# Five mixer steps of the second tile ahead of the first stage, norm parameters spread by TensorE, and a last group of four rows in three parts

## The diff under test

Steps 1 and 2 of tile 1's mixer are put between steps 22 and 23 of tile 0's, steps 3 and 4 between the queries of heads 0 to 2, and step 5 into slot 0 of the first stage; the first stage then does steps 6 to 23 in its slots 1 to 23. The broadcast loads of the norm parameters are replaced by one load of all eight rows into eight partitions, from which a TensorE matmul with one column of the identity, repeated, spreads a row over 128 partitions, in two halves, and ScalarE copies them out of PSUM. The last group of four rows of the last head is done as two rows, one and one. The diff, cut; the three engines' parts follow in the order TensorE, ScalarE, VectorE.

```diff
-            17: ("gate_r1",), 18: ("br_a0", "br_a1"), 19: ("br_r0",), 20: ("br_r1",), 21: ("mix0",),
-            22: ("mix1",) if t else ("mix1", "keys"), 23: ("x1T0", "x1T1")}[step]
-
-
-
-QUERY_AT = {3: 3, 6: 4, 11: 5, 15: 6, 19: 7, 24: 8, 25: 9, 30: 10}
-SCORE_AT = {4: 3, 7: 4, 12: 5, 16: 6, 20: 7, 25: 8, 26: 9, 31: 10}
+            17: ("gate_r1",), 18: ("br_a0", "br_a1"), 19: ("br_r0",), 20: ("br_r1", "n1g0", "n1g1"),
+            21: ("n1b0", "n1b1", "mix0"), 22: ("mix1",) if t else ("mix1", "keys"), 23: ("x1T0", "x1T1"),
+            24: ("n2g0", "n2g1", "n2b0", "n2b1")}[step]
...
+def step_at(stage, slot):
+
+    if stage + 1 == TILES:
+        return None
+    if slot == 27:
+        return 24
+    if stage:
+        return slot if slot in range(1, 24) else None
+    return {0: 5, **{1 + i * 22 // 17: 6 + i for i in range(18)}}.get(slot)
...
+QUERY_AT = {1: 3, 6: 4, 11: 5, 15: 6, 19: 7, 24: 8, 25: 9, 30: 10}
+SCORE_AT = {2: 3, 7: 4, 12: 5, 16: 6, 20: 7, 25: 8, 26: 9, 31: 10}
...
-    for step in MIX_STEPS:
+    for step in range(1, 23):
         mix(0, step)
-    query(0)
-    query(1)
-    fills.extend((("s", 0), ("s", 1)))
-    query(2)
-    fills.append(("s", 2))
+    mix(1, 1)
+    mix(1, 2)
+    mix(0, 23)
+    for h in range(3):
+        query(h)
+        fills.append(("s", h))
+        if h < 2:
+            mix(1, 3 + h)
     for stage in range(TILES):
         for slot in range(SLOTS):
             if slot in SCORE_AT and here(stage, SCORE_AT[slot]):
                 fills.append(("s", stage * PH + SCORE_AT[slot]))
             if slot in QUERY_AT and here(stage, QUERY_AT[slot]):
                 query(stage * PH + QUERY_AT[slot])
-            if slot in MIX_STEPS and stage + 1 < TILES:
-                mix(stage + 1, slot)
+            if step_at(stage, slot):
+                mix(stage + 1, step_at(stage, slot))
...
+def parts(head, g):
+
+    first = g * GROUP
+    if (head, g) == (HEADS - 1, N_GROUP - 1):
+        return (first, first + 2), (first + 2, first + 3), (first + 3, first + 4)
+    return ((first, first + GROUP),)
...
+            def norm_row(i, name, layer):
+
+                row = 4 * layer + ("n1g", "n1b", "n2g", "n2b").index(name)
+                for hf in range(2):
+                    bank = start((i, f"{name}{hf}"))
+                    pe.matmul(bank, ident[0:4 * DEPTH, row:row + 1].to_broadcast([4 * DEPTH, P]),
+                              norms_sb[:, hf * BLK:(hf + 1) * BLK], start=True, stop=True
+                              ).then_inc(full((i, f"{name}{hf}")), 1)
...
+                pe.wait_ge(norms_in, 16)
+                norm_row(i, "n1g", i // NT)
+                yield
+                norm_row(i, "n1b", i // NT)
                 wait_used(pe, (i, "br_r1"))
                 by_rows(i, "mix0", mergedT)
...
+                yield
+                norm_row(i, "n2g", (i - 1) // NT)
+                norm_row(i, "n2b", (i - 1) // NT)
...
-            for _ in mixer(0):
-                pass
-            query(0)
-            query(1)
-            score(0)
-            score(1)
-            query(2)
-            score(2)
+            first, mix = mixer(0), mixer(1)
+            for step in range(1, 23):
+                next(first)
+            next(mix)
+            next(mix)
+            next(first)
+            for h in range(3):
+                query(h)
+                score(h)
+                if h < 2:
+                    next(mix)
             pe.wait_ge(tables_in, 16)
             for stage in range(TILES):
-                mix = mixer(stage + 1) if stage + 1 < TILES else iter(())
+                if stage and stage + 1 < TILES:
+                    mix = mixer(stage + 1)
                 for slot in range(SLOTS):
                     if slot in SCORE_AT and here(stage, SCORE_AT[slot]):
                         score(stage * PH + SCORE_AT[slot])
                     if slot in QUERY_AT and here(stage, QUERY_AT[slot]):
                         query(stage * PH + QUERY_AT[slot])
-                    if slot in MIX_STEPS:
+                    if step_at(stage, slot):
                         next(mix, None)
...
-            def norm_parameters(*prms):
-                for n, prm in enumerate(prms):
-                    act.dma_start(lnp[:, n, :], prm.partition_broadcast(P)).then_inc(lnp_in, 16)
+            def norm_row(i, name):
+                n = "gb".index(name[-1])
+                for hf in range(2):
+                    copy(lnp[:, n, hf * BLK:(hf + 1) * BLK], wait_full(act, (i, f"{name}{hf}")), (i, f"{name}{hf}"))
...
+                wait_used(act, (i, "br_a1"))
+                norm_row(i, "n1g")
+                yield
                 wait_used(act, (i, "br_r1"))
-                norm_parameters(ln1_g[i // NT], ln1_b[i // NT])
-                yield
+                norm_row(i, "n1b")
...
-                if i:
-                    act.wait_ge(ln1_done, i + 1)
-                    norm_parameters(ln2_g[(i - 1) // NT], ln2_b[(i - 1) // NT])
+                yield
+                act.wait_ge(ln1_done, i + 1)
+                norm_row(i, "n2g")
+                norm_row(i, "n2b")
...
-            def tanh_of(head, g):
-                cols = slice(g * GROUP, (g + 1) * GROUP)
-                act.wait_ge(pre_done, head * N_GROUP + g + 1)
+            def tanh_of(head, first, end):
+                cols = slice(first, end)
+                act.wait_ge(pre_done, PART_NO[(head, first)] + 1)
                 act.activation(hth[:, cols], hx[:, cols], ACT.Tanh, scale=GELU_C).then_inc(tanh_done, 1)
 
-            def diagonals(head, g):
...
+            act.dma_start(norms_sb[:, :], norms).then_inc(norms_in, 16)
+            first, mix = mixer(0), mixer(1)
+            for step in range(1, 23):
+                next(first)
+            next(mix)
+            next(mix)
+            next(first)
             query_out(0)
+            scores_out(0)
+            next(mix)
             query_out(1)
-            scores_out(0)
             scores_out(1)
+            final_exp(0)
+            next(mix)
             query_out(2)
             scores_out(2)
...
-                    tanh_of(head, g)
-                    diagonals(head, g)
-                    if slot in MIX_STEPS:
+                    for part in parts(head, g):
+                        tanh_of(head, *part)
+                        diagonals(head, *part)
+                    if step_at(stage, slot):
...
-                dve.wait_ge(lnp_in, lnp_count(i, 0))
+                wait_used(dve, (i, "n1g1"))
+                wait_used(dve, (i, "n1b1"))
                 normalise(xs[:, t, :], xs[:, t, :], ln1_done)
+                yield
...
-            for _ in mixer(0):
-                pass
+            first, mix = mixer(0), mixer(1)
+            for step in range(1, 23):
+                next(first)
+            next(mix)
+            next(mix)
             for quarter in range(4):
                 select(0, quarter)
+            next(mix)
             select(1, 0)
             select(1, 1)
             gates(0)
+            next(mix)
...
-                    dots(head, g)
-                    before_tanh(head, g)
-                    weights(head, g)
+                    for part in parts(head, g):
+                        dots(head, *part)
+                        before_tanh(head, *part)
+                        weights(head, *part)
...
-                  w=weight_pieces(*weights))
+                  w=weight_pieces(*weights),
+                  norms=np.stack([inputs[n] for n in ("ln1_g", "ln1_b", "ln2_g", "ln2_b")], 1).reshape(-1, D))
```

More of the change, by code:

```diff
@@ L57 @@
               22: (("mix1", 0), ("mix1", 1))}
-MIX_STEPS = range(1, 24)
 def mix_fills(t, step):
@@ L110, in plan @@
                 query(stage * PH + QUERY_AT[slot])
-            if slot in MIX_STEPS and stage + 1 < TILES:
-                mix(stage + 1, slot)
+            if step_at(stage, slot):
+                mix(stage + 1, step_at(stage, slot))
     return pieces, fills
+def parts(head, g):
[3 more added lines that the diff above has]
+    return ((first, first + GROUP),)
+PARTS = [(h, first) for h in range(HEADS) for g in range(N_GROUP) for first, _ in parts(h, g)]
+PART_NO = {p: n for n, p in enumerate(PARTS)}
 PIECES, FILLS = plan()
@@ L140, with build @@
 N_CONST = _at
-def build(nc, x, w, ln1_g, ln1_b, peer_sub_keys, peer_uv, ln2_g, ln2_b, consts, out):
+def build(nc, x, w, norms, peer_sub_keys, peer_uv, consts, out):
     ctx = ExitStack()
@@ L172, in build @@
         ints = sb("ints", 144, U32)
+        norms_sb = ctx.enter_context(nc.sbuf_tensor("norms_sb", [4 * DEPTH, D], F32))
         def cut(whole, sizes):
@@ L247, in build @@
         tables_in = sem("tables_in")
-        lnp_in = sem("lnp_in")
+        norms_in = sem("norms_in")
         keys_in = sem("keys_in")
@@ L286, in full @@
             return bank_full[FILL_NO[fill] % BANKS]
-        def lnp_count(tile, which):
-            return 64 * tile + 32 * which if tile else 32
```

(49 more changed lines are left out.)

## What the kernel has to compute

```python
def reference(x, w_in, w_moba_out, w_ret_out, w_out, ln1_g, ln1_b, peer_w_query,
              peer_sub_keys, peer_u, peer_v, ln2_g, ln2_b):
    for l in range(DEPTH):                                    # 2
        mix = token_mixer(x, w_in[l], w_moba_out[l], w_ret_out[l], w_out[l])
        x = layer_norm(DN_ALPHA * x + mix, ln1_g[l], ln1_b[l])
        ffn = peer_ffn(x, peer_w_query[l], peer_sub_keys[l], peer_u[l], peer_v[l])
        x = layer_norm(DN_ALPHA * x + ffn, ln2_g[l], ln2_b[l])
    return x

def token_mixer(x, ...):      # 13 input units of 512 columns: q, k, v of two branches, gates
    proj = einsum('bsd,de->bse', x, w_in)
    ...                       # causal attention (8 heads of 64), retention (4 heads), group norm
    merged = sigmoid(gate_a) * (y_a @ w_moba_out) + sigmoid(gate_r) * (y_r @ w_ret_out)
    return merged @ w_out

def peer_ffn(xc, ...):        # for 128 tokens
    q = einsum('ld,de->le', xc, w_query).reshape(L, 8, 2, 128)
    s = einsum('lhpd,pkd->lhpk', q, sub_keys)                 # 2 x 128 keys
    ...                       # top 16 of each half, top 16 of the 256 sums -> fin_i, g
    h = gelu(einsum('ld,lhkd->lhk', xc, expert_u[fin_i]))
    return einsum('lhk,lhkd->ld', g * h, expert_v[fin_i])
```

## The kernel as it stood

| | |
|---|---|
| median of 3 runs | 1865.07 us (1863.81 to 1866.39) |
| the profiled execution | 1863.79 us, its span 1862.0 us |
| PE, PEld busy | 1651.3 us (89%), 930.7 us (50%) |
| DVE, ACT, POOL busy | 1119.5 us (60%), 294.0 us (16%), 483.8 us (26%) |
| DMA | 733.57 MB, mean 394 GB/s |
| chain that ended last | PE 60%, DMA 24%, DVE 8%, issue 4%, POOL 2% |
| first weighted row on TensorE, last | 203.8 us, ends 1852.1 us |

### Profiler output for the unedited kernel

How to read it: one execution, slowest core, us unless ns; L and a number is a source line. 1 busy time by engine, 2 the same in 40 slices (tenths; PEclk the granted TensorE clock), 3 DMA queues, 4 the chain that set the end, 5 groups by cost and what they waited for, 6 DMA issues and landing times.

```text
span 1862.0 us, 19169 instructions
## 1 busy us (share of the span) xinstructions
PE 1651.3 (89%) x6196; PEld 930.7 (50%) x6196; DVE 1119.5 (60%) x3162; ACT 294.0 (16%) x946; POOL 483.8 (26%) x516
## 2 busy tenths in 40 slices
PE   7997599999987889999987879999998777889876
PEld 3595255577643445457744435557764333434332
DVE  1113666565565767556566776747456677777764
ACT  0200112211111111211111111211111111111110
POOL 0000322222223322322222322222223333334331
PEclk9998799999989999999998999999999998999898
DMA  8686999999999999999999999999999999999994
GB/s 308 236 286 214 390 421 420 421 420 420 421 421 414 403 381 421 421 421 420 420 421 420 407 382 421 421 422 405 421 420 420 421 422 363 422 421 421 421 422 206
DMA packets 102596, 733.57 MB, mean 394 GB/s; under 512 B 11360, under 2 KB 12000, under 8 KB 14304
## 3 DMA queue, kind: packets, MB, share of 16 engines
q0 software_dynamic: 73728, 536.90, 69.7%
q1 hardware_dynamic: 26464, 186.92, 25.2%
q10 hardware_dynamic: 2304, 8.53, 1.2%
HBM read 731.26 MB, written 1.05 MB: 393 GB/s over the span
## 4 chain that ended last, share of the span: by engine, by line
PE 60%; DMA 24%; DVE 8%; issue 4%; POOL 2%; ACT 1%; DVEq 1%; POOLq 0%; SPq 0%; ACTq 0%
PE banks L542 29%; DMA uv_sb<-in_peer_uv,ints 24%; PE banks L356 14%; PE banks L367 8%; PE banks L516 5%; DVE uv_sb L977 4%; POOL uv_sb L327 2%; PE banks L487 1%; PE banks L347 1%; DVEq L728 1%; ACT diag_sb L691 1%; PE banks L451 1%; PE banks L462 1%; DMA w_ring<-in_w 0%; ACT small L683 0%
## 5 line engine op out<-in xcount | busy, mean ns | idle before, releaser
L542 PE MATMUL banks<-uv_sb,diag_sb 128*128 128x512 f32 x2048 | 954.8, 621 | 172.8 <-ACT diag_sb L691 172.5
L327 POOL DMA_INDIRECT uv_sb<-in_peer_uv,ints x512 | 483.6, 944 | 1345.6 <-PE banks L542 1135.4
L977 DVE CUSTOM_DVE_ANT_0 uv_sb<-uv_sb,banks 128x1024 f32<-128x1024 f32 x512 | 610.8, 1219 | 342.3 <-DMA uv_sb<-in_peer_uv,ints 332.3
L542 PEld LDWEIGHTS banks<-uv_sb,diag_sb 128*128 128x128 f32 x2048 | 398.3, 199 | 675.8 <-issue 466.3
L356 PE MATMUL banks<-w_ring,xT_sb 128*128 128x512 f32 x576 | 255.6, 598 | 5.6 <-ACT xT_sb L571 5.6
L683 ACT ACTIVATE small<-small 128x4 f32<-128x4 f32 x128 | 26.4, 206 | 1079.3 <-DVE small L993 1079.3
L356 PEld LDWEIGHTS banks<-w_ring,xT_sb 128*128 128x128 f32 x576 | 108.3, 192 | 133.8 <-issue 127.6
L691 ACT ACTIVATE diag_sb<-const_sb,small 128x128 f32<-128x128 f32 x512 | 163.6, 390 | 29.7 <-DVE small L998 29.7
L516 PEld LDWEIGHTS banks<-x1T_sb,w_ring 128*128 128x128 f32 x1024 | 121.5, 196 | 13.5 <-issue 12.4
L516 PE MATMUL banks<-x1T_sb,w_ring 128*128 128x128 f32 x1024 | 122.1, 279 | 0.7 <-ACT x1T_sb L571 0.7
L367 PEld LDWEIGHTS banks<-xT_sb,w_ring 128*128 128x128 f32 x1024 | 116.5, 192 | 3.1 <-issue 2.9
(11 more groups left out here) (111 smaller groups left out, 827.4 us busy)
## 6 DMA issues: line engine op xcount, KB each, us to landing
w_ring<-in_w SPq DMA_DIRECT2D x176, 1024.0 KB, 9.4
uv_sb<-in_peer_uv,ints POOLq DMA_INDIRECT x512, 13.7
pg_sb<-in_ln_g ACTq DMA_DIRECT2D x7, 512.0 KB, 8.6
pg_sb<-in_ln_b ACTq DMA_DIRECT2D x7, 512.0 KB, 12.0
const_sb<-in_consts ACTq DMA_DIRECT2D x1, 1096.0 KB, 7.6
x_sb<-in_x SPq DMA_DIRECT2D x2, 512.0 KB, 4.8
out<-x_sb SPq DMA_DIRECT2D x2, 512.0 KB, 7.9
keys_sb<-in_peer_sub_keys SPq DMA_DIRECT2D x2, 128.0 KB, 9.5
```

Source lines behind the costliest of these rows:

```text
L327: pool.indirect_dma_start(uv_rows[:, n % UV_RING, :], None, uv_flat, bass.IndirectOffsetOnAxis(ap=idx[h % 3][:, j:j + 1], axis=0)).then_in ...
L542: last = pe.matmul(acc[:, hf, :], diags[:, n % DIAGS, :], uv_rows[:, n % UV_RING, D + hf * BLK:D + (hf + 1) * BLK], start=False, stop=(hea ...
L977: dve.tensor_tensor_reduce(out=row, in0=row, in1=x_ps, scale=1.0, scalar=0.0, op0=ALU.mult, op1=ALU.add, accum_out=hd[:, j:j + 1])
```

## Measured

The kernel now needs 1.3% less time.

| | before | after |
|---|---|---|
| median (lowest to highest) | 1865.73 us (1863.81 to 1868.1, 4 runs) | 1841.87 us (1839.49 to 1844.5, 4 runs) |
| ratio, 95% interval | | 0.9872 (0.9852 to 0.9892) |
| span of the profiled execution | 1862.0 us | 1838.6 us |
| bytes by DMA | 733.57 MB | 726.27 MB |

The changed kernel takes 23.9 us less: 1.3% faster, where 31 us were forecast. First the page of the changed kernel, its DMA queues (kind, packets, MB, share of 16 engines).

A forecast was written before the change was run, and what follows sets the result against it. DMA was taken as the limit from 190 us on, at 420 GB/s. Loads 15, steps 12.5 and end 5, less 1.7 for prologue matmuls, gave 31 us saved: 1834 us, range 1824 to 1846.

The forecast's parts named there:

- Loads, 15 us less 1.7: Full DMA stretch: twelve broadcast loads, 6.29 MB, gone, 15 us; spreading matmuls charged only in the prologue, 1.7 us.
- Steps, 12.5 us: Prologue's tail, 160 to 190 us: moved mixer steps let five more weight pieces, 5.24 MB, land before gathers fill DMA.
- Start of the gathers, counted as zero: End of the prologue: no gain or loss counted for when the gathers start, 0 us.
- End, 5 us: After the last row: two matmuls, 1.7 us, remain instead of eight, 7.15 us; 5 us go.
- The way to the other side: Moved units delay first rows and gathers, spreading matmuls block full banks in the stages: 1875 us; slower given 0.02.

## Afterwards

### Why the prediction was right on the direction and too high by 7 us

The change made the kernel 23.9 us faster (1865.73 to 1841.87 us). The forecast was 31 us, as a sum of three terms: 12 broadcast loads in the full DMA stretch, 15 us, less 1.7 us for spreading matmuls in the prologue; five pieces of weights moved earlier, 12.5 us; six of eight matmuls gone after the last row, 5 us. The range of 1824 to 1846 us held the time.

**Main cause.** Three things carry the gain, told here from the profiled executions (23.4 us between their spans) by when each stage starts, that is by its first tanh; a stage is one of the four pairs of layer and tile. First, mixer steps of the second tile moved ahead of the first stage let weight pieces land while DMA was partly idle: 9.9 us at the start of stage 1. Spreading takes 1.8 us of that back. Second, in stages 1 and 2 together 11.8 us, from two parts that need each other: bytes leave a stretch in which DMA runs at 420 GB/s, and the fourth query of each stage, 3.57 us of TensorE, goes from slot 3 to slot 1. Without the loads but with the query in slot 3 the two stages gain 5.2 us, with the query in slot 1 but the loads kept nothing. Third, the rest, from stage 3 on, is 3.5 us shorter, 2.5 of them by the split of the last group.

Each part was also undone alone. With the mixer steps and the query put back the kernel took 1856.69 us, 14.8 us more than the changed one; with the broadcast loads back 1851.13 us, 9.3 us more; with the last group whole 1843.77 us, 1.9 us more. That the three sum to 26.0 us, near the 23.9 in all, proves little: the gain that query and loads bring only together is in both of the first two. That it was the traffic of the loads and not a wait for the parameters is read from the traces: with the loads in place, no wait of an engine is put down to one of them.

**Loads, 15 us less 1.7: the step that was too high.** The prediction took all bytes as time and charged TensorE nothing for the spreading matmuls in the stages, since it waits for gathered rows in late slots, and 1.7 us in the prologue. Measured were 9.3 us in place of 13.3. The traces have 2.4 us lost at the first tanh and, where the bytes are worth 5 us a stage, 0.5 us gained in stage 0, 7.0 in stage 1 and 5.7 in stage 2. The last two are that high only because of the moved query; with the query in its old slot they were 2.7 and 2.5 us. So without that line of the diff, of which the prediction said nothing, the term would have come to some 3 us (an estimate: 5.2 less the 1.8 lost up to stage 1), and the total came as near as it did partly by luck. What the prediction left out is that TensorE is close to being a second limit: it was busy 345.06 of the 370 us from 190 to 560 us before the change, and its share of the chain of waits is 54% with the loads and 63% with the matmuls instead. How much of the shortfall the matmuls' own 24 us cause is not shown, as no run dropped the loads without adding matmuls. With the two parameters of the prologue loaded, in place of four matmuls of 3.69 us, the kernel took 1840.12 us against 1841.87 us, with overlapping runs; its lead of 1.5 us at the first tanh was gone at the start of stage 1.

**Steps, 12.5 us: near in mechanism, incomplete in its account.** Five pieces more were forecast to land before the gathers fill DMA, since each leaves its place in the ring when TensorE has used it. With the steps undone, four pieces fewer had moved by 200 us (46.27 against 50.47 MB), 10 us at full rate, and the start of stage 1 moved by 9.9 us. The rest of the 14.8 us is the query: with it alone back in slot 3 the kernel took 1848.91 us, 7.0 us more, because its 3.57 us then stand in a slot that TensorE fills already. With the loads in place, where the query brought nothing, steps and split end together gave 13.9 us (1865.08 to 1851.13 us), where the forecast had 17.5.

**Start of the gathers, counted as zero: right in size by luck.** They start at 187.0 us before and 186.5 us after. But moving the steps brought them 4.0 to 4.7 us forward, and spreading in the prologue set them back by 3.5 to 4.2 us: with loads kept and the steps moved they start at 183.1 us, with loads gone and the steps unmoved at 191.2 us.

**End, 5 us: too high.** The sum counted the matmuls after the last row, 7.15 us, down to 1.7. It left out that the group before it is still on TensorE: sixteen matmuls at 0.86 us are 13.8 us, and TensorE took 14.02 us for them without a gap. The split removes only TensorE's wait between the two groups, 2.9 us in the trace with the last group whole; the medians differ by 1.9 us.

**The way to the other side** was moved units delaying the first rows while spreading matmuls block the stages, 1875 us. The first part came, small: the first tanh is 7.3 us later (202.9 to 210.2 us), to which both the moved steps (3.2 us without the loads, 4.9 with them) and spreading (2.4 to 4.1 us) add; it is paid back twice in stage 0 (439.1 to 423.8 us). The second part is seen at most in stage 0, where the loads' removal gained only 0.5 us.

**Left open.** Loads of 120 partitions that nobody reads, 6.9 MB in all, added to the changed kernel brought it to 1876.02 us, 34 us more and twice their time at full rate. While they were under way DMA counted as busy and moved 340 and 325 GB/s in two windows of 8 us, about 21 us lost over all twelve of them in the stages, where the real loads of 128 partitions left the stream at 414 to 418 GB/s. Why the former slow it is not settled; for this reason they say little about the real loads or the matmuls. Nor is it shown why stage 0 gained so little from the loads' removal.

### What to carry to other kernels

Where DMA is full and another engine is nearly so, price a trade between them on both: here bytes worth 5 us a stage gave 0.5, 7.0 and 5.7 us, and the last two only with a query moved out of TensorE's way. Look for the quiet lines of a diff: a query moved by two slots was worth about 7 us, once the loads were gone. When each part is undone alone, what two parts bring only together is counted twice, so undo them in pairs as well. Let a control differ in one thing: idle loads of 120 instead of 128 partitions slowed the stream, which the real ones did not. Before cutting the work after the last transfer, ask whether the engine that does it is still busy with the group before.

### What was not expected of the hardware

A matmul that sums over 8 rows (8x512) took as long as one over 128: 3.69 us for eight instructions, 0.46 us each, beside 14.00 us for 32, 0.44 us each.

Broadcast loads of 120 partitions beside a full stream slowed it: a DMA share of 1.03 with 340 GB/s in a stretch of 8 us, where a share of 1.02 goes with 418 GB/s beside loads of 128 partitions before the change.

TensorE's clock differs between kernels at the same place. Before the change the last 32 instructions took 17.01 us, after 3.78 us of waiting; in the changed kernel 14.00 us, after 3.44 us of waiting. The granted clock is 0.50 from 1835 to 1840 us in the first, the lower of two levels, and 1.00 over the whole run of the second; the first weight loads last 0.34 us there and 0.19 us here. The length of the wait alone does not tell which comes: with the last group whole, sixteen instructions took 10.06 us after a wait of 3.13 us, in the changed kernel 7.13 us after one of 3.16 us. It did not set the end of the kernel before, whose chain ran through the last gather, which landed at 1842.2 us, and VectorE. The Trainium skill, page "TensorE: Matmul & The Clock Gate", part "The HAM clock gate", knows two states, 1.2 and 2.4 GHz; the trace agrees, with a granted clock of 0.50 in the stretch of 190 to 195 us before the change, where TensorE had been idle since 183.3 us, and 1.00 from 240 to 300 us, where it works without a gap (windows of the kernel before):

```profile
190.00:195.00 5.00, 0.00 (x0) 0.00 (x0) 2.47 (x4) 0.00 (x0) 3.78 (x5) 0.50 0.96 375
240.00:300.00 60.00, 60.00 (x193) 30.32 (x193) 35.67 (x97) 9.05 (x29) 14.99 (x16) 1.00 1.01 421
```
